# Products of the identity at three places of PE's stream around each layer norm

## The chip, the cores and the metric

The kernel runs on one core of one Trainium2 chip. The metric is the device time of one execution in microseconds (us), as a median over several executions. The other times are read from a profile of one execution. The engines go by the profile's names: PE (TensorE's matmuls), PEld (its weight loads), DVE (VectorE), ACT (ScalarE), POOL (GpSimd) and SP (the queue that issues most transfers).

## The reference, cut to what matters

One inference step of a decoder with two layers and a width of 1024 is computed for 544 tokens (512 of a prompt, 32 of eight running sequences). Each layer has three sub-layers, and each of these ends in the same way:

```python
def post_norm(x, delta, i, j):
    return layer_norm(ALPHA * x + delta, ln_gain[i, j], ln_bias[i, j])

def half_ffn(x, i, f, j):
    return post_norm(x, 0.5 * swiglu(x, ffn_w_gate[i, f], ffn_w_up[i, f], ffn_w_down[i, f]), i, j)
...
xp, xs = half_ffn(xp, i, 0, 0), half_ffn(xs, i, 0, 0)
...
xp, xs = post_norm(xp, yp, i, 1), post_norm(xs, ys, i, 1)
xp, xs = half_ffn(xp, i, 1, 2), half_ffn(xs, i, 1, 2)
```

So there are six norms, each between two large projections, and the first matmul after a norm needs the norm's result.

## The kernel before, in words

Activations lie with the features on the 128 partitions: `z[:, m, :]` holds feature tile m of 8 for all 544 tokens. The tokens are cut into two halves h of 272 columns. Every float32 product is made of three matmuls on operands split into a high and a low part (lines 762 to 764), and a weight tile of 1024 rows, a "unit", is loaded, split by ACT (line 1182, high part) and DVE (line 1446, low part) and then multiplied.

Each engine's program is written by hand, phase after phase: `up` (gate and up projections), `down` (the FFN's output projection), `qkv`, attention, `wo` (attention's output projection). Order between the engines comes from semaphores alone. The six norms are called norm 0 to norm 5 here: norms 0, 2, 3 and 5 end a `down` phase (`project_down`), norms 1 and 4 end a `wo` phase (`project_wo`).

While a phase projects, DVE adds each finished tile m to z (line 1469), and PE sums z and its square over the features with matmuls by a matrix of 1/1024 (`stats(n, m, hs)`, lines 810 and 813; the squares come from ACT, line 1209). When all eight tiles of a half are in, ACT squares the mean (line 1214), DVE makes variance and reciprocal (lines 1478 and 1480), ACT takes the root (line 1219), DVE subtracts the mean and scales (lines 1485 and 1493), ACT applies gain and bias and writes the high part `xh` (lines 1227 and 1228), and DVE writes the low part `xl` (line 1499) and signals `x_lo[h]`, in four steps of two tiles, called q0 to q3 here. Half 0 goes first: its last tiles are computed ahead of those of half 1, so that its norm runs beside the projection of half 1. On ACT and DVE the steps of both halves stand in one fixed order.

After the norm, `first_units` runs the first two units of the next phase, first for all of half 0 and then for all of half 1, with a wait on `x_lo[h]` ahead of each feature tile: 48 matmuls for a half, 12 for each q. Each following unit waits until ACT and DVE have split its weights, and these wait until an earlier unit has been multiplied. Norm 5 is the last; after it z is transposed and written out (line 1116).

PSUM has eight banks: 0 to 3 hold the two units' results by slot and half, 4 and 5 the sums of the two halves, 6 and 7 the sums of squares.

Of the kernel before, what the change touches and what calls it, by code (L numbers as in the profile page):

```python
# [20 lines left out]
P = 128  # L21
# [86 lines left out]
def build(nc, t, o):  # L108
# [4 lines left out]
    with ExitStack() as ctx:  # L113
# [3 lines left out]
        def sb(name, shape, dt=F32, scope=None):  # L117
            return (scope or ctx).enter_context(nc.sbuf_tensor("sb_" + name, shape, dt))
# [23 lines left out]
        ident = sb("ident", [P, P])  # L142
# [88 lines left out]
        bank = [ctx.enter_context(nc.psum_tensor(f"bank{i}", [P, 512], F32)) for i in range(8)]  # L231
# [121 lines left out]
        def skewed(eng, n_pairs, stages):  # L353

            last = max(lag for _, lag in stages)
            for s_ in range(4):
                for fn, lag in stages:
                    if s_ >= lag:
                        fn(0, s_ - lag)
            with eng.Fori(1, n_pairs) as i:  # L360
                for s_ in range(4):
                    for fn, lag in stages:
                        fn(i + (s_ - lag) // 4, (s_ - lag) % 4)
            for s_ in range(last):
                for fn, lag in stages:
                    if s_ < lag:
                        fn(n_pairs - 1, 4 + s_ - lag)
# [12 lines left out]
        count = {"kt": [0, 0], "ss": [0, 0], "cp": 0, "v": 0}  # L380
        for r in runs:
            r.kt_before, r.ss_before, r.cp_after, r.cp0 = [], [], [], count["cp"]
            for i, (gi, g, kind, p_) in enumerate(r.items):
                b = i % 2
# [65 lines left out]
        for layer in range(2):  # L450
# [12 lines left out]
            for p_ in range(L["end"]):  # L463
                if p_ < len(tiles):
                    x = Load(kv_ring, KV_SLOTS, tiles[p_])
                    L["k"].append(x)
                    n, g, taus = x.what
# [46 lines left out]
        def sq_count(n, m, h=None):  # L514
            ev = sq_events[n]
            return sq0[n] + (ev.index((m, None)) if (m, None) in ev else ev.index((m, h))) + 1
# [239 lines left out]
        def _(pe):  # L756
            def gemm(slot, ks, hi, lo, s, hs, start, stop):

                for k in ks:
                    for h in hs:  # L760
                        a = acc(s, h)
                        pe.matmul(a, wl[slot][:, k, :], hi(k)[:, halves[h]], start=start and k == 0, stop=False)  # L762
                        pe.matmul(a, wh[slot][:, k, :], lo(k)[:, halves[h]], start=False, stop=False)  # L763
                        last = pe.matmul(a, wh[slot][:, k, :], hi(k)[:, halves[h]], start=False, stop=stop and k == ks[-1])  # L764
                return last
# [12 lines left out]

            def first_units(ph, n):

                for j in range(2):
                    pe.wait_ge(wl_rdy, ph.u0 + j + 5)
                    pe.wait_ge(acc_free[j], ph.t0 // 2 + 2)
                for h in range(2):
                    for k in range(KC):
                        pe.wait_ge(x_lo[h], KC * n + k + 1)
                        for j in range(2):
                            mm = gemm(j, [k], x_hi_, x_lo_, j, (h,), True, k == KC - 1)
                            if h == 1 and k == KC - 1:
                                mm.then_inc(mm_done, 1)  # L790

            def all_read(ph):
                for s in range(2):
                    pe.wait_ge(acc_free[s], (ph.t0 + ph.tiles) // 2 + 2)

            def centre(n):

                for h in range(2):
                    pe.wait_ge(z_add[h], KC * n + 1)
                    mm = pe.matmul(bank[4 + h][:, 0:HALF], ones_c[:], z[:, 0, halves[h]], start=True, stop=True)  # L800
                mm.then_inc(c_mm, 1)

            def stats(n, m, hs=(0, 1)):

                for h in hs:
                    if m:
                        pe.wait_ge(z_add[h], KC * n + m + 1)
                    else:
                        pe.wait_ge(z0_rdy, n + 1)
                    pe.matmul(bank[4 + h][:, 0:HALF], ones[:], z[:, m, halves[h]], start=m == 0, stop=m == KC - 1)  # L810
                for h in hs:
                    pe.wait_ge(sq_rdy, sq_count(n, m, h))
                    mm = pe.matmul(bank[6 + h][:, 0:HALF], ones[:], sqb[m % 2][:, halves[h]], start=m == 0, stop=m == KC - 1)  # L813
                mm.then_inc(st_read, 1)

            def acc_ready(ph, n, m):

                if m < 2:
                    pe.wait_ge(acc_free[m], ph.t0 // 2 + 2)
                else:  # L820
                    pe.wait_ge(z_add[1], KC * n + m - 1)

            def project_down(ph, n):

                def part(i, hs, ks=range(FU)):
                    m, u = i // 2, i % 2
                    return gemm(u, ks, lambda k: hh[:, u * FU + k, :], lambda k: hl[:, u * FU + k, :], m % 2, hs, u == 0, u == 1)

                def weights_ready(i):
                    pe.wait_ge(wl_rdy, ph.u0 + i + 5)  # L830
                    pe.wait_ge(hl_rdy, FC * ph.ffn + (FC if i % 2 else FU) + 2)
                for i in range(14):
                    weights_ready(i)
                    if i % 2 == 0:
                        acc_ready(ph, n, i // 2)
                    part(i, (0, 1)).then_inc(mm_done, 1)
                    if i == 2:
                        centre(n)
                    if i == 5:
                        stats(n, 0)  # L840
                    if i >= 5 and i % 2:
                        stats(n, (i - 3) // 2)
                weights_ready(14)
                acc_ready(ph, n, 7)
                part(14, (0,))
                weights_ready(15)
                part(15, (0,)).then_inc(half_done, 1)
                stats(n, 6)
                part(14, (1,), range(5))
                stats(n, 7, (0,))  # L850
                part(14, (1,), range(5, FU)).then_inc(mm_done, 1)
                part(15, (1,)).then_inc(mm_done, 1)
                stats(n, 7, (1,))

            def project_wo(ph, n):

                def part(i, hs, ks=range(KC)):
                    return gemm(i % 2, ks, x_hi_, x_lo_, i % 2, hs, True, ks[-1] == KC - 1)
                for i in range(6):
                    pe.wait_ge(wl_rdy, ph.u0 + i + 5)  # L860
                    acc_ready(ph, n, i)
                    if i == 1:
                        part(i, (0, 1), range(4))
                        centre(n)
                        part(i, (0, 1), range(4, KC)).then_inc(mm_done, 1)
                    else:
                        part(i, (0, 1)).then_inc(mm_done, 1)
                    if i >= 4:
                        stats(n, 2 * i - 8)
                        stats(n, 2 * i - 7)  # L870
                for i in (6, 7):
                    pe.wait_ge(wl_rdy, ph.u0 + i + 5)
                    acc_ready(ph, n, i)
                    mm = part(i, (0,))
                mm.then_inc(half_done, 1)
                stats(n, 4)
                stats(n, 5)
                part(6, (1,)).then_inc(mm_done, 1)
                stats(n, 6, (0,))
                stats(n, 7, (0,))  # L880
                part(7, (1,)).then_inc(mm_done, 1)
                stats(n, 6, (1,))
                stats(n, 7, (1,))

            def tokens_major(R, b):
# [5 lines left out]
            def qkv_run(ph, n):  # L891

                r = ph.run

                def turn(it, j):

                    pe.wait_ge(acc_free[(j - 1) % 2], it * 2 + ((ph.t0 + j - 1) // 2 + 3))
                    pe.wait_ge(tr_free[(j - 1) % 2], it * 2 + ((r.tr0 + j - 1) // 2 + 2))
                    tokens_major(r.R, (j - 1) % 2)
                if ph.paired:  # L900
                    first_units(ph, n)
                for j in range(RAW):
                    if j > 1 or not ph.paired:
                        unit(ph, 0, j)
                    if j:
                        turn(0, j)
                with pe.Fori(1, ph.units // RAW) as it:
                    for j in range(RAW):
                        unit(ph, it, j)
                        turn(it, j)  # L910
                turn(ph.units // RAW, 0)
# [1145 lines left out]
```

## Time and profile before

| | |
|---|---|
| median of 3 executions | 3434.04 us (3431.99 to 3437.78) |
| the profiled execution, its own time | 3430.63 us |
| its span, first to last instruction | 3428.8 us |
| PE busy / DVE / ACT / POOL, share of the span | 86% / 37% / 27% / 25% |
| mean granted TensorE clock | 0.917 |

PE is the engine with the most work, and DVE and ACT have less than half as much. The shares are means over the whole step; around a norm they are different. The granted clock is given as a share of 2.4 GHz; it has two levels in this trace, 1.00 (2.4 GHz) and 0.50 (1.2 GHz).

### The profile page before, as it was taken

The page shows a single profiled execution, that of the slowest core. Times are in us where ns is not written, and L with a number is a line of the kernel's source. Part 1 is how long each engine was busy: PE and PEld are TensorE (multiplying, and loading weights), DVE is VectorE, ACT ScalarE, POOL GpSimd, SP SyncE. Part 2 cuts the span into 40 slices and gives each one's busy share as a digit, 9 for nine tenths or more (in the row PEclk, how much of TensorE's full clock was granted, in tenths as well). Part 3 has the DMA queues.
Part 4 walks back from the last instruction along what each step waited for, and adds up shares of the span by engine and source line. Part 5 has one row for each costly group of instructions (what it writes and reads, how often), then busy time and mean ns, then how long its engine had stood idle before and what let it go on. Part 6 is the DMA issues. An engine that isn't in the chain of part 4 may idle for free. (4 is left out here: it accounts for less than half of the span.)

```text
span 3428.8 us, 53740 instructions
## 1 busy us (share of the span) xinstructions
PE 2956.0 (86%) x20802; PEld 2682.3 (78%) x20802; DVE 1270.8 (37%) x1846; ACT 942.4 (27%) x1805; POOL 850.2 (25%) x834
## 2 busy tenths in 40 slices
PE   7997989647899998999968698687974787899998
PEld 7997988526899998999968697676961222899998
DVE  2222243584422224222233224241358665422223
ACT  2221133431422213222133123131234341322212
POOL 2221122161222202223022123021226552132210
PEclk9998999858999999999989899798985898999999
DMA  6558432002466634665321332213305676365651
GB/s 219 203 203 245 142 73 54 7 24 88 136 213 203 199 130 145 204 203 198 118 85 46 95 109 63 72 54 100 110 13 172 239 284 241 100 203 204 208 168 49
DMA packets 466215, 482.08 MB, mean 141 GB/s; under 512 B 60351, under 2 KB 439344, under 8 KB 461921
## 3 DMA queue, kind: packets, MB, share of 16 engines
q1 hardware_dynamic: 456056, 467.46, 41.4%
q0 software_dynamic: 6416, 12.20, 1.3%
q8 instruction: 85, 1.39, 0.2%
q10 hardware_dynamic: 3616, 0.69, 0.1%
q14 instruction: 42, 0.34, 0.0%
HBM read 466.46 MB, written 199.42 MB: 194 GB/s over the span
## 5 line engine op out<-in xcount | busy, mean ns | idle before, releaser
L762 PE MATMUL bank<-sb_xh,sb_wl 128*128 128x272 f32 x4416 | 1307.6, 296 | 118.7 <-DVE sb_wl L1446 93.6
L764 PE MATMUL bank<-sb_xh,sb_wh 128*128 128x272 f32 x4416 | 1293.7, 293 | 0.0
L763 PE MATMUL bank<-sb_xl,sb_wh 128*128 128x272 f32 x4416 | 1290.2, 292 | 0.0
L762 PEld LDWEIGHTS bank<-sb_xh,sb_wl 128*128 128x128 f32 x4416 | 849.5, 192 | 129.7 <-issue 71.1
L1446 DVE TENSOR_TENSOR sb_wl<-sb_raw,sb_wh 128x1024 fp32r<-128x1024 f32 (+1 forms) x340 | 451.3, 1328 | 1128.6 <-ACT sb_wh L1182 1119.9
L763 PEld LDWEIGHTS bank<-sb_xl,sb_wh 128*128 128x128 f32 x4416 | 850.2, 193 | 0.4
L764 PEld LDWEIGHTS bank<-sb_xh,sb_wh 128*128 128x128 f32 x4416 | 848.4, 192 | 0.0
L1182 ACT CAST sb_wh<-sb_raw 128x1024 fp32r<-128x1024 f32 (+1 forms) x340 | 376.5, 1110 | 1068.9 <-PE bank L764 964.6
L762 PE MATMUL bank<-sb_hh,sb_wl 128*128 128x272 f32 x1408 | 412.9, 293 | 19.7 <-DVE sb_wl L1446 19.7
L764 PE MATMUL bank<-sb_hh,sb_wh 128*128 128x272 f32 x1408 | 406.6, 289 | 0.0
L763 PE MATMUL bank<-sb_hl,sb_wh 128*128 128x272 f32 x1408 | 405.1, 288 | 0.0
L1870 POOL CAST sb_hh<-sb_h 128x544 f32 x88 | 130.2, 1480 | 765.1 <-DVE sb_h L1455 765.1
L762 PEld LDWEIGHTS bank<-sb_hh,sb_wl 128*128 128x128 f32 x1408 | 265.5, 189 | 21.2 <-DVE sb_wl L1446 19.9
L763 PEld LDWEIGHTS bank<-sb_hl,sb_wh 128*128 128x128 f32 x1408 | 266.2, 189 | 1.3
L764 PEld LDWEIGHTS bank<-sb_hh,sb_wh 128*128 128x128 f32 x1408 | 265.5, 189 | 0.0
L1977 POOL TENSOR_TENSOR sb_dprb<-sb_dkvb,sb_dqbb 128x1024 f32<-128x1024 f32 x64 | 167.2, 2624 | 108.5 <-ACT sb_dqbb L1356 69.6
L1455 DVE TENSOR_TENSOR sb_h<-sb_sil,bank 128x272 f32<-128x272 f32 x176 | 69.0, 434 | 267.9 <-PE bank L764 267.9
L1850 POOL TENSOR_SCALAR sb_z<-sb_z 128x544 f32<-128x544 f32 x48 | 80.9, 1710 | 327.7 <-DVE sb_xl L1499 304.8
L1007 PE MATMUL bank<-sb_dq2b,sb_pick 128*128 128x512 f32 x192 | 93.9, 567 | 73.5 <-ACT sb_dqbb L1356 54.5
L1189 ACT ACTIVATE sb_sil<-bank 128x272 f32<-128x272 f32 x88 | 35.0, 397 | 442.1 <-PE bank L764 442.1
L1007 PEld LDWEIGHTS bank<-sb_dq2b,sb_pick 128*128 128x128 f32 x192 | 39.6, 227 | 146.9 <-ACT sb_dqbb L1356 113.5
L1037 PE MATMUL bank<-sb_dkvb,sb_dpb 128*16 128x512 f32 x384 | 137.4, 664 | 13.3 <-DMA sb_dkvb<-in_cache_b_kv 12.4
(243 smaller groups left out, 2875.4 us busy)
## 6 DMA issues: line engine op xcount, KB each, us to landing
out_state_b_s<-in_cache_b_kv SPq DMA_DIRECT2D x176, 704.0 KB, 6.2
sb_dkvb<-in_cache_b_kv SPq DMA_DIRECT2D x144, 512.0 KB, 5.6
sb_raw<-in_ffn_w_gate SPq DMA_DIRECT2D x88, 512.0 KB, 3.8
sb_raw<-in_ffn_w_up SPq DMA_DIRECT2D x88, 512.0 KB, 4.0
sb_raw<-in_ffn_w_down SPq DMA_DIRECT2D x64, 704.0 KB, 4.7
sb_raw<-in_attn_b_w_qkv SPq DMA_DIRECT2D x72, 512.0 KB, 3.9
out_state_b_s<-in_cache_b_kv SPq DMA_DIRECT2D x32, 1016.0 KB, 7.3
out_state_b_s<-in_cache_b_kv SPq DMA_DIRECT2D x4, 1984.0 KB
```

The lines of the kernel that those rows point to most:

```text
L762: pe.matmul(a, wl[slot][:, k, :], hi(k)[:, halves[h]], start=start and k == 0, stop=False)
L763: pe.matmul(a, wh[slot][:, k, :], lo(k)[:, halves[h]], start=False, stop=False)
L764: last = pe.matmul(a, wh[slot][:, k, :], hi(k)[:, halves[h]], start=False, stop=stop and k == ks[-1])
L1007: pe.matmul(bank[c][:], pick[:, tok:tok + 1].to_broadcast([P, P]), D["q2"][:, y.g, c * 512:(c + 1) * 512], start=True, stop=True).then_inc ...
L1037: mm = pe.matmul(bank[2 + 4 * (n % 2) + c][32 * tau:32 * tau + HEADS, 0:w], D["p"][:, g, n * DEC + tau, :], D["kv"][x.slot][:, c * w:(c + ...
L1182: act.copy(wh[j % 2][:, 0:ph.chunks, :], raw[j][:, 0:ph.chunks, :]).then_inc(wh_rdy, 1)
L1189: act.activation(sil[b][:, halves[0]], acc(0, 0), ACT.Silu)
L1446: dve.tensor_tensor(wl[j % 2][:, 0:ph.chunks, :], raw[j][:, 0:ph.chunks, :], v.bitcast(F32), ALU.subtract).then_inc(wl_rdy, 1)
L1455: last = dve.tensor_tensor(h32[b][:, halves[h]], sil[b][:, halves[h]], acc(1, h), ALU.mult)
L1850: pool.tensor_scalar(z[:, c, :], z[:, c, :], ALPHA, None, ALU.mult).then_inc(ln_ax, 1)
L1870: pool.tensor_copy(hi, h32[b][:]).then_inc(hh_rdy, 1)
L1977: pool.tensor_tensor(D["pr"][y.slot][:].rearrange("p (k r d) -> p k r d", r=rep, d=HD), kk, D["qb"][y.slot][:].rearrange("p (k r d) -> p k ...
```

## The change

A helper `keep_busy(b, count)` issues `count` matmuls of the 128 x 128 identity by itself into the first 128 columns of bank b. Nothing reads the result, and no semaphore is waited for or signalled. It is called at four places of PE's program: in `first_units` of every phase but the first (so after norms 0 to 4), 12 times ahead of the waits and 20 times between the two halves; in `project_down` (norms 0, 2, 3, 5), 10 times ahead of the statistics of half 1's last tile; in `project_wo` (norms 1 and 4), 16 times between the statistics of half 1's tile 6 and those of its tile 7. That is 5 x 32 + 4 x 10 + 2 x 16 = 232 products. The programs of the other engines keep their order.

```diff
             def first_units(ph, n):
 
+                if n:
+                    keep_busy(0, 12)
                 for j in range(2):
                     pe.wait_ge(wl_rdy, ph.u0 + j + 5)
                     pe.wait_ge(acc_free[j], ph.t0 // 2 + 2)
                 for h in range(2):
+                    if h and n:
+                        keep_busy(6, 20)
                     for k in range(KC):
...
+            def keep_busy(b, count):
+
+                for _ in range(count):
+                    pe.matmul(bank[b][:, 0:P], ident[:], ident[:], start=True, stop=True)
...
                 part(15, (1,)).then_inc(mm_done, 1)
+                keep_busy(0, 10)
                 stats(n, 7, (1,))
...
                 part(7, (1,)).then_inc(mm_done, 1)
                 stats(n, 6, (1,))
+                keep_busy(0, 16)
                 stats(n, 7, (1,))
```

At the end of norm 1 (the `wo` phase of layer 0), PE's order before was as follows; L764 is the projection's last matmul, L810 and L813 the statistics of tile 6 and then of tile 7, and L762 the first matmul of the next phase.

```order
L764 MATMUL bank<-sb_xh,sb_wh 128x272
L810 MATMUL bank<-sb_z,sb_ones 128x272
L813 MATMUL bank<-sb_sqb,sb_ones 128x272
L810 MATMUL bank<-sb_z,sb_ones 128x272
L813 MATMUL bank<-sb_sqb,sb_ones 128x272
L762 MATMUL bank<-sb_xh,sb_wl 128x272
```

In the changed kernel the same place reads as below, where lines 810 and 813 have become 819 and 822.

```order
L764 MATMUL bank<-sb_xh,sb_wh 128x272
L819 MATMUL bank<-sb_z,sb_ones 128x272
L822 MATMUL bank<-sb_sqb,sb_ones 128x272
L799 MATMUL bank<-sb_ident 128x128 x16
L819 MATMUL bank<-sb_z,sb_ones 128x272
L822 MATMUL bank<-sb_sqb,sb_ones 128x272
L799 MATMUL bank<-sb_ident 128x128 x12
L762 MATMUL bank<-sb_xh,sb_wl 128x272
```

Sixteen products now stand behind the statistics of tile 6 and ahead of those of tile 7, and twelve ahead of the next phase.

At norm 5, the end of the program, PE's order before was this; L1116 are the transposes of the result.

```order
L762 MATMUL bank<-sb_hh,sb_wl 128x272
L763 MATMUL bank<-sb_hl,sb_wh 128x272
L764 MATMUL bank<-sb_hh,sb_wh 128x272
L810 MATMUL bank<-sb_z,sb_ones 128x272
L813 MATMUL bank<-sb_sqb,sb_ones 128x272
L1116 MATMUL bank<-sb_ident,sb_z 128x128 x32
```

In the changed kernel it is this, with the transposes at line 1127.

```order
L762 MATMUL bank<-sb_hh,sb_wl 128x272
L763 MATMUL bank<-sb_hl,sb_wh 128x272
L764 MATMUL bank<-sb_hh,sb_wh 128x272
L799 MATMUL bank<-sb_ident 128x128 x10
L819 MATMUL bank<-sb_z,sb_ones 128x272
L822 MATMUL bank<-sb_sqb,sb_ones 128x272
L1127 MATMUL bank<-sb_ident,sb_z 128x128 x32
```

Ten products stand between the projection's last matmul and the statistics of half 1's last tile, as they do at norms 0, 2 and 3.

## Rows read from the trace of the kernel before

**Rows 1.** Who PE waited for: us in total, times, longest.

```profile
PE bank L762 <- DVE sb_xl L1499: 20.5, 12, 3.1
```

**Rows 2.** Stretches around norms 0 and 4: busy times, then granted clock, DMA share.

```profile
473.00:503.70 30.70, 22.42 (x124) 20.11 (x124) 19.47 (x27) 17.66 (x34) 9.17 (x7) 0.83 0.42 109
...
2974.90:3009.10 34.20, 23.97 (x123) 21.29 (x124) 22.09 (x31) 22.61 (x42) 8.14 (x5) 0.75 0.31 104
```

**Rows 3.** Timeline of PE, norms 1 and 4: start, duration, instructions, [idle before].

```profile
872.37 1.27 PE L810 MATMUL bank<-sb_z,sb_ones 128*128 128x272 f32 x2 [5.02 <-DVE sb_z L1469]
...
874.60 1.11 PE L810 MATMUL bank<-sb_z,sb_ones 128*128 128x272 f32 x2
...
2980.13 1.11 PE L810 MATMUL bank<-sb_z,sb_ones 128*128 128x272 f32 x2
2981.04 0.99 PE L813 MATMUL bank<-sb_sqb,sb_ones 128*128 128x272 f32 x2
```

**Rows 4.** Stretches at norm 1: the statistics of half 1, and behind `first_units`.

```profile
872.30:875.70 3.40, 3.33 (x7) 2.21 (x8) 2.03 (x4) 2.43 (x5) 0.00 (x0) 0.50 1.01 355
...
899.60:903.00 3.40, 3.33 (x14) 3.33 (x15) 1.84 (x4) 0.00 (x0) 3.40 (x3) 0.51 0.75 244
```

**Rows 5.** Timeline of ACT, norms 1 and 4: the squared mean of half 1.

```profile
876.29 0.40 ACT L1214 ACTIVATE sb_sqb<-bank 128x272 f32<-128x272 f32 x1 [1.55 <-PE bank L813]
...
2982.06 0.40 ACT L1214 ACTIVATE sb_sqb<-bank 128x272 f32<-128x272 f32 x1 [1.80 <-PE bank L813]
```

**Rows 6.** Timeline of DVE, norms 1 and 4: the variance of half 1.

```profile
877.30 0.43 DVE L1478 SCALAR_TENSOR_TENSOR sb_rstd<-bank,sb_sqb 128x272 f32<-128x272 f32 x1
...
2982.83 0.43 DVE L1478 SCALAR_TENSOR_TENSOR sb_rstd<-bank,sb_sqb 128x272 f32<-128x272 f32 x1
```

**Rows 7.** Chain of work that ended last, norm 5: start, duration, what.

```profile
3408.03 0.14 PE bank L764
...
3408.76 0.73 PE bank L810 x2
...
3409.99 0.41 ACT sb_sqb L1214
3410.41 0.45 DVE sb_rstd L1478
```

**Rows 8.** Timeline of DVE: the last low part of half 1, norms 0 and 2.

```profile
494.60 0.73 DVE L1499 TENSOR_TENSOR sb_xl<-sb_z,sb_xh 128x544 fp32r<-128x544 f32 x1 [1.30 <-ACT sb_z L1228]
...
1326.10 0.72 DVE L1499 TENSOR_TENSOR sb_xl<-sb_z,sb_xh 128x544 fp32r<-128x544 f32 x1 [1.29 <-ACT sb_z L1228]
```

**Rows 9.** Timeline of PE: the around the end of `first_units`, norms 0, 1 and 2.

```profile
496.86 0.28 PE L764 MATMUL bank<-sb_xh,sb_wh 128*128 128x272 f32 x1
...
899.67 0.60 PE L762 MATMUL bank<-sb_xh,sb_wl 128*128 128x272 f32 x1 [2.60 <-DVE sb_wl L1446]
...
1329.06 0.29 PE L764 MATMUL bank<-sb_xh,sb_wh 128*128 128x272 f32 x1
```

**Rows 10.** Timeline of PE, norm 0: its waits.

```profile
472.77 0.73 PE L810 MATMUL bank<-sb_z,sb_ones 128*128 128x272 f32 x2 [1.65 <-DVE sb_z L1469]
473.93 0.72 PE L813 MATMUL bank<-sb_sqb,sb_ones 128*128 128x272 f32 x2 [0.43 <-ACT sb_sqb L1209]
...
484.08 0.39 PE L762 MATMUL bank<-sb_xh,sb_wl 128*128 128x272 f32 x1 [0.58 <-DVE sb_xl L1499]
...
488.97 0.39 PE L762 MATMUL bank<-sb_xh,sb_wl 128*128 128x272 f32 x1 [3.12 <-DVE sb_xl L1499]
```

**Rows 11.** Float32 products of 128 columns in attention: timeline of PE, and a stretch.

```profile
2090.03 3.75 PE L929 MATMUL bank<-sb_kb,sb_qsb 128*128 128x128 f32 x16 [4.36 <-POOL sb_qsb L1935]
...
2095.33 0.83 PE L929 MATMUL bank<-sb_kb,sb_qsb 128*128 128x128 f32 x6
...
2095.33 1.06 PE L929 MATMUL bank<-sb_kb,sb_qsb 128*128 128x128 f32 x8
...
2094.30:2100.00 5.70, 5.05 (x40) 4.57 (x41) 3.56 (x10) 3.61 (x12) 2.73 (x10) 1.00 0.00 0
```

## The prediction

> **What bounds the kernel now.** I first read who waited for whom. PE waits often around the norms: 12 waits for the low part, 20.5 us together [rows 1], and one for DVE's addition ahead of half 1's statistics at each norm, between 1.65 us and 5.02 us [rows 3, 10]. The windows come next: five stretches of 24 to 34 us hold norms 0 to 4, and the clock granted in them is 0.72 to 0.83; the first of the five stands at 0.83 and the last at 0.75 [rows 2]. Each length times what is missing to 1 gives 5.2, 6.8, 8.6, 5.1 and 8.6, together 34 us. That is the most that a clock held at 2.4 GHz could return.
>
> Then I followed the norm on the other engines, since a wait of PE is worth something only if PE ends last. At norm 0 the last low part ends at 494.60 + 0.73 = 495.33, and the last of the 12 matmuls that need it starts at 496.86 [rows 8, 9]. That is 1.53 us for 12 steps, or about 0.125 each, which is PE at its full pace right after the release. So half 1's matmuls end when DVE's last low part lets them, although the clock was halved earlier in the same stretch. Norms 1, 3 and 4 read alike. At norm 2 the same distance is 1326.82 to 1329.06, or 2.24 us [rows 8, 9], so there the half clock left PE 0.7 us behind. The chain through a norm is: statistics on PE, ACT's squared mean, DVE's variance, reciprocal and scaling, ACT's gain, DVE's low part. PE sets the end only through the moment at which its statistics are ready.
>
> **The price of one product.** The trace has no identity product, but attention has plain float32 products of the same shape, two records each. After 6 records a burst shows 0.83 us and after 8 it shows 1.06 [rows 11], so a record takes 0.115 us and a product 0.23. At the half clock 16 records took 3.75 us [rows 11], at most 0.23 a record; I take twice the full-clock price, 0.46 a product. The two durations are rounded to 0.01, so the range of a record is 0.11 to 0.12.
>
> **Ten products in `project_down`, norms 0, 2 and 3.** They take 2.3 us in a wait of 1.65 us [rows 10], so L810 starts some 0.5 us later. But L813 waited another 0.43 us for ACT's square [rows 10], which does not depend on PE, and that hides the delay. Cost: 0 (0.2 if the cover is short; DVE's work ahead of the variance would still hide it).
>
> **Twelve products ahead of `first_units`.** At norm 0 they run from about 474.4 to 477.2, and the 24 matmuls of q0 and q1 to 480.2. The last matmuls of half 0 cannot start before 484.08 [rows 10]. Cost: 0.
>
> **Twenty products between the halves.** Half 0 ends at 484.08 + 12 x 0.125 = 485.6; the products take 4.6 us, to 490.2, and half 1, which was let go at 488.97 [rows 10], starts 1.2 us late. At an unbroken full clock its 48 matmuls take 6.0 us, so the last starts at about 496.1. The low part allows 496.86. Cost: 0, with 0.7 us to spare. At norm 2, PE's backlog goes: -0.7.
>
> **Sixteen products in `project_wo`, norms 1 and 4.** These do not stand in a wait. The wait of 5.02 us lies ahead of tile 6's statistics [rows 3], the products lie behind them, and tile 7's statistics followed those of tile 6 with no gap. At norm 1 they start at 874.60, where L810 stood. The clock is half until 875.7 [rows 4]: 1.1 us for 4.8 records, and the other 27.2 records take 3.1 us, together 4.2. From L810's start to ACT's squared mean the full clock takes 3409.99 - 3408.76 = 1.23 us [rows 7]. So L1214 starts at 874.60 + 4.2 + 1.23 = 880.05 instead of 876.29, 3.8 us later. It already waits for PE, 1.55 us before [rows 5]. DVE's variance follows L1214 by 0.42 at norm 5, where it waits for nothing else [rows 7]. At norm 1 it comes 1.01 later [rows 5, 6], so 0.6 us are cover. Behind L1214 and L1478 everything on ACT and DVE stands in a fixed order, up to the last low part. Cost: 3.2 us. At norm 4 the half clock lasts to about 2981.8 (the pair at 2981.04 still takes 0.99): 1.7 us for 7.3 records and 2.8 for the rest, 4.5 + 1.23 - 1.93 = 3.8, less a cover of 0.77 - 0.42 = 0.35 [rows 3, 5, 6]. Cost: 3.5 us.
>
> **Ten products at norm 5.** Here no next phase covers anything. They start behind L764 at about 3408.05, take 2.3 us to 3410.35, and L1214 follows at 3411.6 instead of 3409.99 [rows 7]. L810, L1214 and L1478 are on the chain that ended last. Cost: 1.6 us.
>
> **Behind the norms.** After half 1 PE waits 2.60 us for new weights [rows 9], which nothing fills, and the clock was then half for 3.4 us at norms 0, 1, 2 and 4 while PE had work: 3.33 us busy in one such stretch [rows 4]. Each costs 1.7 us, 6.8 together. The gap stays as it was, so I count 0; the bounds are all four gone (-6.8) and norm 3 hit too (+1.7).
>
> **Sum.** 3.2 + 3.5 + 1.6 - 0.7 = 7.6 us with 0.115 a record; with 0.11 or 0.12 the three costs move by about 0.15, 0.15 and 0.1, so 7.2 to 8.0. The 1.23 us of norm 5 hold a start of L810 after a wait, which it no longer has behind the products, and that takes some tenths off three times. I take 7. Against the profiled execution that is 3430.63 + 7 = 3437.6. The median of the runs shown lies 3.4 us above this execution, so the forecast there is 3434.04 + 7 = 3441.0, a ratio of 1.002. That is just at the 0.2% (6.9 us) which a measurement of this kernel can tell from no change.
>
> **What the Trainium skill says of it.** The page "TensorE: Matmul & The Clock Gate", section "Why this matters for your kernels", advises keeping matmul bursts free of idle gaps, as the clock halves otherwise. By that rule the change returns up to the 34 us above; the rows say that nearly all of this is hidden behind DVE and ACT. Its section "Part 4: PE-mode transpose" says that transposes do not engage the full clock. The identity products are not transposes by their form; if they were counted so, the third rival below would hold.
>
> **Rivals.**
> First, the denser PE keeps the full clock across the 2.60 us behind the norms too: 7 - 6.8 = +0.2 us, 3434.2, no change. For it: at norm 3 the clock did hold. Against it: the gap itself is not filled.
> Second, tile 7's statistics are not what the chain waits for, so that the sixteen products are hidden: 1.6 - 0.7 = +0.9, 3434.9, no change. Against it: L1214 waited 1.55 and 1.80 us for exactly these [rows 5].
> Third, the products do not lift the clock. Then sixteen cost 3.1 us more at two norms, ten 2.3 more at norm 5, and twenty 4.6 more at five norms, of which 0.7 is hidden: 6.2 + 2.3 + 19.5 = 28 on top of 7, so 3469, slower. Against it: at the half clock only L929's products ran from 2090.03 on, and at 2094.30 the clock was full [rows 11]. For it: those had real data, and an identity is mostly zeros.
> Fourth, on the other side: PE is what ends last in the norms, and the clock's loss comes back. It decides from the point where more than 7.7 of the 34 us return; all of it would give 3434.04 - 34 + 7.7 = 3407.7. Against it are the 1.53 us of norm 0.
>
> **Chances.** The forecast has 0.66, and as it sits on the line, half of that counts as no change. First rival 0.13, second 0.09, third 0.06, fourth 0.04, and 0.02 for other slow outcomes. Slower: 0.33 + 0.06 + 0.02, about 0.42; no change: 0.33 + 0.13 + 0.09, about 0.54; faster: 0.04. The range goes from a us below the first rival (3433) to 3434.04 + 7.6 + 1.7 and the spread of the runs above their median, 3.7 (3447). I give 3441.0.
>
> **What would show it.** Right: in norms 1 and 4 the sixteen products take 4.0 to 4.6 us, L1214 idles 4.9 to 5.7 us for L822, and from there to the end of half 1 all distances are as before; at norm 5 L1214 comes 1.5 to 1.7 us later; at norms 0, 2 and 3 the distance from DVE's first variance to the last low part is unchanged, and the last matmul follows it by 1.5 us. Wrong: twenty products that take over 5.5 us, a half clock in half 1's matmuls, or a last low part that comes earlier.

## The result and the profile after

The changed kernel took 3443.43 us as a median of 19 executions (3437.5 to 3449.69), the kernel before 3435.38 us in 19 executions beside them (3430.16 to 3437.78). The ratio is 1.0025, with a 95% interval of 1.0018 to 1.0032: the change costs about 8.6 us (6.2 to 11.0). The profiled execution of the changed kernel has a span of 3440.2 us and a mean granted clock of 0.924 (3428.8 us and 0.917 before). In its code all lines behind the new helper are some ten further down: 810 and 813 are 819 and 822, 1214 is 1225, 1478 is 1489, 1480 is 1491, 1499 is 1510, and the products stand in line 799.

The first view is the table of stretches around norms 0 to 4, with the columns of [rows 2]: start and end, length, busy time of PE, PEld, DVE, ACT and POOL, granted clock, DMA share and GB/s. The last line is the stretch right behind the one at norm 1.

```profile
474.90:505.60 30.70, 26.51 (x192) 24.63 (x191) 19.47 (x27) 17.71 (x34) 9.13 (x7) 0.94 0.40 105
874.10:904.80 30.70, 27.56 (x202) 25.68 (x203) 18.43 (x27) 19.77 (x37) 4.51 (x3) 0.94 0.25 82
1310.70:1341.40 30.70, 25.86 (x203) 24.73 (x202) 18.63 (x26) 17.65 (x32) 9.51 (x6) 1.00 0.30 103
1742.10:1766.30 24.20, 20.12 (x158) 18.75 (x156) 16.08 (x23) 15.58 (x29) 4.38 (x4) 1.00 0.39 129
2983.50:3017.70 34.20, 30.48 (x214) 28.60 (x215) 20.51 (x29) 20.34 (x38) 6.07 (x4) 0.90 0.23 76
...
904.80:908.20 3.40, 3.40 (x17) 3.40 (x17) 1.50 (x3) 0.00 (x0) 3.40 (x3) 0.50 0.96 326
```

The clock is 0.90 to 1.00 where it was 0.72 to 0.83. The stretch of half clock behind norm 1 lay inside the window before (899.6 to 903.0) and lies just outside it now, so its 1.7 us are added: 1.8 + 1.8 + 1.7 + 0 + 0 + 3.4 = 8.7 us of full speed are missing, where 34 were. So the clock stays full far longer with the products, and about 25 us of lost speed are gone; the kernel is slower all the same.

The next view is PE's timeline at norm 1, which answers to [rows 3].

```profile
874.36 1.27 PE L819 MATMUL bank<-sb_z,sb_ones 128*128 128x272 f32 x2 [5.02 <-DVE sb_z L1480]
875.52 1.27 PE L822 MATMUL bank<-sb_sqb,sb_ones 128*128 128x272 f32 x2
876.59 4.16 PE L799 MATMUL bank<-sb_ident 128*128 128x128 f32 x32
880.58 0.62 PE L819 MATMUL bank<-sb_z,sb_ones 128*128 128x272 f32 x2
881.04 0.62 PE L822 MATMUL bank<-sb_sqb,sb_ones 128*128 128x272 f32 x2
```

The wait of 5.02 us is still there, ahead of tile 6's statistics. The sixteen products (32 records) begin where tile 7's statistics began, and these come 4 us later. ACT and DVE at the same place, beside [rows 5, 6]:

```profile
881.70 0.40 ACT L1225 ACTIVATE sb_sqb<-bank 128x272 f32<-128x272 f32 x1 [4.97 <-PE bank L822]
...
882.13 0.44 DVE L1489 SCALAR_TENSOR_TENSOR sb_rstd<-bank,sb_sqb 128x272 f32<-128x272 f32 x1 [2.76 <-ACT sb_sqb L1225]
```

ACT's wait for PE has grown from 1.55 to 4.97 us, and DVE, which had none there, now idles 2.76 us. From L810 (now L819) to the variance it was 877.30 - 872.37 = 4.93 us and is now 882.13 - 874.36 = 7.77: +2.84.

At norm 4, first PE before the change, then PE, two stretches and a row of DVE after it:

```profile
2977.90 1.27 PE L810 MATMUL bank<-sb_z,sb_ones 128*128 128x272 f32 x2 [5.02 <-DVE sb_z L1469]
...
2984.34 1.27 PE L819 MATMUL bank<-sb_z,sb_ones 128*128 128x272 f32 x2 [5.02 <-DVE sb_z L1480]
2985.50 1.27 PE L822 MATMUL bank<-sb_sqb,sb_ones 128*128 128x272 f32 x2
2986.56 5.53 PE L799 MATMUL bank<-sb_ident 128*128 128x128 f32 x32
...
2986.90:2990.30 3.40, 3.40 (x18) 3.40 (x18) 2.41 (x3) 0.00 (x0) 0.00 (x0) 0.50 0.24 70
2990.30:2994.00 3.70, 3.70 (x31) 3.54 (x31) 0.49 (x2) 0.95 (x3) 0.00 (x0) 1.00 0.78 272
...
2993.48 0.44 DVE L1489 SCALAR_TENSOR_TENSOR sb_rstd<-bank,sb_sqb 128x272 f32<-128x272 f32 x1 [4.13 <-ACT sb_sqb L1225]
```

Here 3.7 us of the products ran at the half clock, not 1.7, since the clock was half up to 2990.3, and they took 5.5 us. The distance to the variance is 2993.48 - 2984.34 = 9.14 us against 2982.83 [rows 6] - 2977.90 = 4.93: +4.21.

Norm 0 on PE, beside [rows 9, 10], with DVE's last low part:

```profile
475.12 0.62 PE L819 MATMUL bank<-sb_z,sb_ones 128*128 128x272 f32 x2
475.86 0.73 PE L822 MATMUL bank<-sb_sqb,sb_ones 128*128 128x272 f32 x2
...
487.63 4.63 PE L799 MATMUL bank<-sb_ident 128*128 128x128 f32 x40
...
498.80 0.29 PE L764 MATMUL bank<-sb_xh,sb_wh 128*128 128x272 f32 x1
...
496.54 0.73 DVE L1510 TENSOR_TENSOR sb_xl<-sb_z,sb_xh 128x544 fp32r<-128x544 f32 x1 [1.30 <-ACT sb_z L1239]
```

The last matmul starts 498.80 - (496.54 + 0.73) = 1.53 us after the low part, which is the distance of before to the hundredth. Twelve and twenty products more have not moved it, and neither has the full clock.

Norm 2, where this distance was 2.24 us [rows 8, 9]:

```profile
1331.00 0.73 DVE L1510 TENSOR_TENSOR sb_xl<-sb_z,sb_xh 128x544 fp32r<-128x544 f32 x1 [1.30 <-ACT sb_z L1239]
...
1333.26 0.29 PE L764 MATMUL bank<-sb_xh,sb_wh 128*128 128x272 f32 x1
```

Here it is 1333.26 - 1331.73 = 1.53 us too, so PE is no longer behind.

Behind norm 4 the reciprocals of half 1 and of norm 5's half 0 show what a stretch of half clock there cost; the first two lines are from before, when there was one, the last two from the changed kernel, which has none at this place.

```profile
2983.30 1.85 DVE L1480 RECIPROCAL sb_rstd<-sb_rstd 128x272 f32<-128x272 f32 x1
3402.71 1.85 DVE L1480 RECIPROCAL sb_rstd<-sb_rstd 128x272 f32<-128x272 f32 x1
...
2993.95 1.85 DVE L1491 RECIPROCAL sb_rstd<-sb_rstd 128x272 f32<-128x272 f32 x1
3411.89 1.85 DVE L1491 RECIPROCAL sb_rstd<-sb_rstd 128x272 f32<-128x272 f32 x1
```

419.41 us have become 417.94, 1.5 less.

Last, the chain that ended last at norm 5, beside [rows 7]:

```profile
3417.21 0.12 PE bank L764
3417.33 2.23 PE bank L799 x20
3419.56 0.46 PE bank L819 x2
3420.03 0.47 PE bank L822 x2
3420.50 0.02 issue
3420.52 0.41 ACT sb_sqb L1225
```

The ten products are now a link of the chain; L764 to ACT's squared mean was 3409.99 - 3408.03 = 1.96 us and is 3420.52 - 3417.21 = 3.31: +1.35.

### The profile page after: what moved, and what is told of

Its sections match the earlier page's. It is cut to its first block and busy times, and to the rows that moved or that the text cites. A ratio compares the mean times of both kernels' runs of the same rounds, so it can differ in the third digit from the quotient of the medians.

```text
span 3440.2 us, 54668 instructions
## 1 busy us (share of the span) xinstructions
PE 2990.6 (87%) x21266; PEld 2718.6 (79%) x21266; DVE 1268.7 (37%) x1846; ACT 942.6 (27%) x1805; POOL 853.0 (25%) x834
## 5 line engine op out<-in xcount | busy, mean ns | idle before, releaser
L762 PE MATMUL bank<-sb_xh,sb_wl 128*128 128x272 f32 x4416 | 1297.8, 294 | 100.6 <-DVE sb_wl L1457 89.0
L764 PE MATMUL bank<-sb_xh,sb_wh 128*128 128x272 f32 x4416 | 1284.4, 291 | 0.0
L762 PEld LDWEIGHTS bank<-sb_xh,sb_wl 128*128 128x128 f32 x4416 | 839.9, 190 | 109.1 <-issue 71.2
L763 PEld LDWEIGHTS bank<-sb_xl,sb_wh 128*128 128x128 f32 x4416 | 840.5, 190 | 0.4
L764 PEld LDWEIGHTS bank<-sb_xh,sb_wh 128*128 128x128 f32 x4416 | 838.8, 190 | 0.0
L762 PE MATMUL bank<-sb_hh,sb_wl 128*128 128x272 f32 x1408 | 412.8, 293 | 20.7 <-DVE sb_wl L1457 20.7
L764 PE MATMUL bank<-sb_hh,sb_wh 128*128 128x272 f32 x1408 | 406.5, 289 | 0.0
L762 PEld LDWEIGHTS bank<-sb_hh,sb_wl 128*128 128x128 f32 x1408 | 265.4, 189 | 22.2 <-DVE sb_wl L1457 20.9
L764 PEld LDWEIGHTS bank<-sb_hh,sb_wh 128*128 128x128 f32 x1408 | 265.3, 188 | 0.0
```

## The experiments

Four kernels each carried a part of the change and ran on one chip, with the kernel before at 3434.92 us. The line numbers differ a little from kernel to kernel; a difference in us is the median of before times the ratio less 1, with the interval worked out in the same way.

**All but the sixteen.**

```diff
                 stats(n, 6, (1,))
-                keep_busy(0, 16)
                 stats(n, 7, (1,))
```

> The change without the sixteen products in the wo phases (norms 1 and 4); the twelve, the twenty and the ten stay. Theory A (the sixteen stand on the chain through the norm, since statistics of tile 7 wait behind them; the others lie in waits that end on DVE): the distance from L810 of tile 6 (half 1) to the start of the third unit falls back to that of before, 27.3 us at norms 1 and 4, and the time is 5.5 to 7.5 us under that of the changed kernel, so -2 to +3 us against before. Theory B (every product costs its share wherever it stands, 8.05 us over 232 products): 200 products are left, +6.9 us against before.

Measured: 3431.99 us, ratio 0.9993 (0.9984 to 1.0002), so -2.4 us (-5.5 to +0.7). Theory B's +6.9 is out; theory A's range of -2 to +3 begins just above the point, and the interval reaches into it. Between the reciprocals of half 0 and half 1 at norm 1 this kernel has 12.47 us, the kernel before 12.49, and the kernel with the sixteen alone, the next experiment, 15.34. The timelines of DVE, first of this kernel and then of the kernel before:

```profile
872.57 1.85 DVE L1490 RECIPROCAL sb_rstd<-sb_rstd 128x272 f32<-128x272 f32 x1
885.04 1.85 DVE L1490 RECIPROCAL sb_rstd<-sb_rstd 128x272 f32<-128x272 f32 x1
```

```profile
865.28 1.85 DVE L1480 RECIPROCAL sb_rstd<-sb_rstd 128x272 f32<-128x272 f32 x1
877.77 1.85 DVE L1480 RECIPROCAL sb_rstd<-sb_rstd 128x272 f32<-128x272 f32 x1
```

**The sixteen alone.**

```diff
-                if n:
-                    keep_busy(0, 12)
...
-                    if h and n:
-                        keep_busy(6, 20)
...
-                keep_busy(0, 10)
```

> Only the sixteen products in the wo phases; the twelve, the twenty and the ten are gone. Theory A: +5.5 to +7.5 us against before, with norms 1 and 4 longer by 2.8 to 4.3 us each and norms 0, 2, 3 and 5 as before. Theory B (a share for each of 232 products): 32 are left, +1.1 us.

Measured: 3445.13 us, ratio 1.0028 (1.0019 to 1.0037), +9.6 us. Theory B's +1.1 is out; A's range, +5.5 to +7.5, lies below the point, and the interval (+6.5 to +12.7) reaches into it.

```profile
870.48 1.85 DVE L1486 RECIPROCAL sb_rstd<-sb_rstd 128x272 f32<-128x272 f32 x1
885.82 1.85 DVE L1486 RECIPROCAL sb_rstd<-sb_rstd 128x272 f32<-128x272 f32 x1
```

That is the 15.34 us of norm 1, +2.85 (norm 4: 16.86, +4.37). These two make 7.2 us of the 9.6.

**The ten alone.**

```diff
-                if n:
-                    keep_busy(0, 12)
...
-                    if h and n:
-                        keep_busy(6, 20)
...
-                keep_busy(0, 16)
```

> Only the ten products in project_down (norms 0, 2, 3 and 5). Theory A: norms 0, 2 and 3 unchanged to 0.2 us, and at norm 5 the distance from the projection's last matmul to ACT's squared mean grows by 1.3 to 1.6 us; the time is +1 to +2 us. Theory B: 40 products, +1.4 us in all, but 0.35 at each of the four norms.

Measured: 3437.49 us, ratio 1.0006 (0.9997 to 1.0015), +2.1 us (-1.0 to +5.2). The time alone could not tell the theories apart, as they forecast nearly the same sum. The chain at norm 5 does:

```profile
3416.10 2.23 PE bank L795 x20
3418.33 0.46 PE bank L815 x2
3418.79 0.47 PE bank L818 x2
3419.28 0.41 ACT sb_sqb L1220
```

Between the two reciprocals norm 5 has 9.54 us against 8.18 before, and norms 0, 2 and 3 have 12.16 to 12.17, as before. All of it lies at norm 5.

**The twelve and the twenty alone.**

```diff
-                keep_busy(0, 10)
...
-                keep_busy(0, 16)
```

> Only the products in first_units, twelve ahead and twenty between the halves. Theory A: the distance from DVE's last low part of half 1 to the third unit stays as before (4.4 us from its end at up phases) at every norm, with 0.7 us gained where before the clock had left PE behind; the time is -4 to +1 us. Theory B: 160 products, +5.5 us.

Measured: 3431.73 us, ratio 0.9988 (0.9979 to 0.9997), -4.1 us (-7.2 to -1.0), at the lower end of theory A's range. 160 of the 232 products made the kernel no slower; theory B's +5.5 is out. From half 0's reciprocal to the third unit the trace has 34.07 us at norms 0, 2 and 3 (34.06, 34.76 and 34.07 before), so the gain of 0.7 at norm 2 shows. What the twelve and the twenty do singly was not tried.

A second four ran together, with the kernel before at 3432.91 us.

**The sixteen one line higher, in the wait, and no ten at norm 5.**

```diff
-                stats(n, 6, (1,))
                 keep_busy(0, 16)
+                stats(n, 6, (1,))
                 stats(n, 7, (1,))
...
-                keep_busy(0, 10)
+                if n < 3 * DEPTH - 1:
+                    keep_busy(0, 10)
```

> The sixteen products stand one line higher, in the wait of 5.02 us ahead of tile 6's statistics, and norm 5 has no ten; the rest is the changed kernel. Theory A: sixteen take 3.7 us of 5.02, so they cost nothing; statistics of half 1 run at a higher clock, but DVE's own work (0.35 to 0.6 us of cover before) bounds the variance, so at most 0.6 us a wo norm is gained. Time -6 to 0 us against before, about as without the sixteen and the ten. Theory B (the products cost wherever they stand): +6.7 us.

Measured: 3430.99 us, ratio 0.9997 (0.9987 to 1.0006), -1.0 us (-4.5 to +2.1): no cost of the 222 products that are left shows, and theory B's +6.7 is out (its own rule, 8.05 us over 232 products, gives +7.7 for 222). PE and, last, DVE's variance at norm 1:

```profile
866.81 3.73 PE L799 MATMUL bank<-sb_ident 128*128 128x128 f32 x32
871.99 0.72 PE L819 MATMUL bank<-sb_z,sb_ones 128*128 128x272 f32 x2 [1.45 <-DVE sb_z L1481]
873.15 0.73 PE L822 MATMUL bank<-sb_sqb,sb_ones 128*128 128x272 f32 x2 [0.43 <-ACT sb_sqb L1221]
873.71 0.62 PE L819 MATMUL bank<-sb_z,sb_ones 128*128 128x272 f32 x2
874.17 0.62 PE L822 MATMUL bank<-sb_sqb,sb_ones 128*128 128x272 f32 x2
...
876.92 0.43 DVE L1490 SCALAR_TENSOR_TENSOR sb_rstd<-bank,sb_sqb 128x272 f32<-128x272 f32 x1
```

The wait shrinks from 5.02 to 1.45 us and the statistics run at the full clock: 874.17 + 0.62 - 871.99 = 2.8 us where it was 3.9 at norm 1 [rows 3, 5]. The distance between the reciprocals stays at 12.49 us. The faster statistics bring nothing: ACT's squared mean ended at 875.23, but DVE had earlier steps to do until the variance began at 876.92, without a wait.

**The same, and products in the wait behind `first_units`.**

```diff
                     for j in range(2, RAW):
+                        if n_norm and j == 2:
+                            keep_busy(7, 11)
                         unit(ph, 0, j)
...
+                    if j == 2 and ph.paired:
+                        keep_busy(7, 6)
                     if j > 1 or not ph.paired:
                         unit(ph, 0, j)
```

> As the kernel with the sixteen moved ahead and no ten at norm 5, and eleven products (six in front of the qkv phases) more in the wait for new weights behind first_units, which was 2.60 us (1.43). Theory A: the half clock that followed this wait at norms 0, 1, 2 and 4 before (1.7 us each) goes, so 3 to 6 us less than without them: -9 to -4 us against before. Rival C: the wait for weights is long enough that eleven products hold the clock, but the unit behind is bound by the split of weights on ACT and DVE, and nothing is gained: -4 to -1 us.

Measured: 3426.89 us, ratio 0.9984 (0.9975 to 0.9993), -5.5 us. That is within A's range, and 4.5 us less than without these products; the interval (-8.6 to -2.4) reaches into rival C's, which the last experiment settles.

**Forty instead of twenty.**

```diff
                     if h and n:
-                        keep_busy(6, 20)
+                        keep_busy(6, 40)
```

> Forty products instead of twenty between the halves, else the changed kernel. Theory A (twenty are hidden with 0.7 us to spare, then PE is the end): 4.6 us more PE at five norms, of which 0.7 is hidden: +3.9 a norm, +19.5 us against the changed kernel, +27.5 against before (+24 to +30). Rival D (half 1 is bound by DVE's steps in the whole, so that forty are hidden too): +8.

Measured: 3458.24 us, ratio 1.0068 (1.0055 to 1.0082), +23.3 us (+18.9 to +28.1). Rival D's +8 is out; the point lies just under theory A's +24 to +30, and the interval reaches into it. Half 0's reciprocal and the third unit at norm 0:

```profile
469.60 1.85 DVE L1491 RECIPROCAL sb_rstd<-sb_rstd 128x272 f32<-128x272 f32 x1
...
507.37 0.39 PE L762 MATMUL bank<-sb_xh,sb_wl 128*128 128x272 f32 x1 [1.50 <-DVE sb_wl L1457]
```

That is 37.77 us; norms 0, 2 and 3 have 37.74 to 37.77 against 34.08 to 34.09 in the changed kernel: 3.7 each, where 3.9 was worked out.

**Only the products behind `first_units`.**

```diff
-                if n:
-                    keep_busy(0, 12)
...
-                    if h and n:
-                        keep_busy(6, 20)
...
-                keep_busy(0, 10)
...
-                keep_busy(0, 16)
...
+                        if n_norm and j == 2:
+                            keep_busy(7, 11)
...
+                    if j == 2 and ph.paired:
+                        keep_busy(7, 6)
```

> Only the eleven (six in front of qkv) products behind first_units; none of the change's own. Theory A: the half clock behind norms 0, 1, 2 and 4 goes, 1.7 us each where it fell: -7 to -3 us against before. Rival C (the unit behind is bound by the split of its weights): 0, within 1.5 us.

Measured: 3428.38 us, ratio 0.9984 (0.9975 to 0.9993), -5.5 us (-8.6 to -2.4), the same as with all the others and inside theory A's range. PE behind norm 1, and two stretches there with the columns of [rows 4]:

```profile
898.69 2.62 PE L795 MATMUL bank<-sb_ident 128*128 128x128 f32 x22
...
898.20:901.20 3.00, 3.00 (x28) 2.92 (x26) 1.03 (x1) 2.56 (x4) 3.00 (x3) 1.00 0.03 8
901.20:904.60 3.40, 3.26 (x27) 3.15 (x26) 2.03 (x4) 0.00 (x0) 3.40 (x2) 1.00 0.54 169
```

In 3.40 us behind the wait PE now runs 27 matmuls at 1.00 where 14 ran at 0.51 [rows 4]. From half 1's reciprocal to the reciprocal of the next norm's half 0 the trace has 417.9 us behind norms 1, 2 and 4, where it was 419.4, 420.1 and 419.4: 5.2 us less. At norm 2 0.7 of that is PE's backlog; the rest is 1.5 us for each stretch of half clock. So the half clock was on the path there. Rival C (nothing gained, within 1.5 us) is out.

## Why the prediction was right, step by step

**The sixteen.** Right in mechanism and nearly in size. Forecast were 3.2 and 3.5 us, measured 2.84 and 4.21, together 7.05 against 6.7, so two errors of opposite sign nearly cancel. At norm 1 the products held tile 7's statistics up for 3.99 us instead of 4.2, and from L819 to ACT it was 1.12 us instead of the 1.23 taken from norm 5. At norm 4 the mis-sized term is the time at the half clock: the stretch of half clock was 6.8 us, as before, but it began 0.8 us ahead of tile 6's statistics instead of 3.0, so 3.7 us of it fell on the products instead of 1.7. They held the statistics up for 5.37 us where 4.5 was forecast. Two signs named beforehand were missed there: the products took 5.53 us (4.0 to 4.6 was named), and ACT idled 6.35 (up to 5.7). The second rival, that tile 7's statistics are not waited for, is ruled out by the sixteen alone (+9.6 us).

**The ten.** Forecast 1.6 us at norm 5 and nothing elsewhere, measured 1.35 and nothing. The products took 2.23 us as forecast, near enough; what was too large is the 1.23 us behind them, which were 3420.52 - 3419.56 = 0.96.

**The twelve and the twenty.** Forecast 0 and -0.7 at norm 2; measured 0 at norms 0 and 3, and -0.67 at norm 2, where the distance from half 0's reciprocal to the third unit went from 34.76 to 34.09. The last experiment, without the twenty, has 34.06 at norm 2 as well, so this gain depends on where the half clock falls and is not shown to be the twenty's own. That little cover was left is shown by the forty products: 40 records more, 4.5 us at 0.112, cost 3.7, so 0.8 was hidden where 0.7 was worked out.

**The price.** 0.115 us a record; 20 records in the chain took 2.23 us, or 0.112. The third rival is ruled out: in the stretch from 2986.90 to 2990.30 PE did nothing but these products, the clock was full behind it, and the twenty took 4.63 us at norm 0, the price of the full clock.

**Behind the norms.** I counted 0 and put bounds of -6.8 and +1.7. In the profiled execution two of the four stretches of half clock were gone there (norms 2 and 4; those of norms 0 and 1 stayed). A stretch was worth 1.5 us, not the 1.7 of the forecast: behind norm 4 the distance between the reciprocals fell from 419.4 to 417.9 us, and behind norm 2 from 420.1 to 417.9, of which 0.67 is counted above. That is -3.0 us which the forecast does not have. In the experiments' traces without products in that wait, two to four remained. The first rival, that the change itself would clear all of them, did not come true; put into that very wait, the products clear all four, in both traces.

**The fourth rival**, that PE ends last in the norms, is ruled out by the changed kernel itself: about 25 of 34 us of missing speed came back, 22 of them inside the norms, and the norms' own distances became shorter in one place alone, by 0.67 us.

**The sum.** The terms in the norms are 2.84 + 4.21 + 1.35 - 0.67 = 7.7 us, against 7 forecast and 8.6 (6.2 to 11.0) measured. With the 3.0 us that came back behind norms 2 and 4, the steps that are explained here come to 4.7 us in the profiled execution, which is below the interval. So the place of each cost is shown, but that the sum of 7 lies so near the measured time is in part luck. The two profiled spans differ by 11.4 us. Beside the 4.7 the second execution was 1.9 us late at norm 0 already, ahead of any product, lost 3.7 between norm 3 and norm 4, in attention and decode, and 0.9 behind norm 5's last reciprocal, which no step here explains. The stretch between the reciprocals of half 0 at norms 3 and 4 ran from 1240 to 1245 us over the ten traces, without an order by kernel, so I take it for the spread between executions; that was not tested. Two small slips of the prediction change nothing: its chances add up to 0.41 for slower and 0.55 for no change, and the fourth rival's 7.7 is the sum's 7.6.

## What to carry to other kernels

Filler in an engine's wait was free here where it ended before the wait did, or not later than the cover behind it allowed. So put it ahead of the waiting instruction and size it below the wait: the same sixteen products cost 7 us one line behind the wait, and no cost showed one line ahead of it. Curing a low granted clock paid here only where the matmul engine ended last; in these norms DVE and ACT did, and 22 us of regained speed gave back less than one microsecond. Look for the place where PE sets the pace: eleven products (six ahead of the qkv phases) in the wait behind the norm, the one that the change left empty, made the kernel 0.16% faster by themselves.

## What the runs showed of the hardware

The granted clock rose from 1.2 to 2.4 GHz behind a stretch in which PE ran nothing but float32 products of an identity by itself, which are almost all zeros (2986.90 to 2990.30 at norm 4). A record of 128 columns took 0.112 us at the full clock (20 in 2.23 us). The moment at which the clock changes is not fixed by the place in the program: behind the same wait of 5.02 us the sixteen products ran 0.9 us at the half clock at norm 1 and 3.7 at norm 4 in the changed kernel, and 3.8 at norm 1 and 0.9 at norm 4 in the kernel with forty.
